# Four quadrants for the samples' new states, and another order of the late stages

## The diff under test

The products that make the samples' new states are put on four 64x64 quadrants of TensorE: samples 0 to 3 still go to bank 2 at the head's own rows, samples 4 to 7 go to bank 7 at the other head's rows. The eviction becomes two of 256 columns, and the store becomes three. The value product and the first residual (r0) are placed in slot 25, u0 in slot 28, and the later stages in other slots.

```diff
-    25: ["invert5a", "samp_r"],
+    25: ["invert5a", "samp_r", "r0"],
     26: ["invert5b", "samp_u"],
-    28: ["samp_out", "r0"],
-    30: ["u0"],
-    31: ["m0"],
-    33: ["r1", "y0", "u1"],
+    28: ["samp_out", "u0"],
+    30: ["m0"],
+    32: ["r1", "y0", "u1"],
     34: ["m1"],
     36: ["r2", "y1", "u2"],
-    37: ["m2"],
-    39: ["r3", "y2", "u3"],
-    40: ["m3", "y3"],
-    42: ["fin"],
-    43: ["mean"],
-    44: ["var"],
+    38: ["m2"],
+    40: ["r3", "y2", "u3"],
+    42: ["m3", "y3"],
+    44: ["fin"],
+    45: ["mean"],
+    47: ["var"],
...
-                sp.dma_start(a["o_rwkv_s"][0, :, bass.ds(2 * p, 2)].rearrange("b h i j -> (h i) b j"), so[:]
+                half = NB // 2
+                sp.dma_start(a["o_rwkv_s"][0, 0:half, bass.ds(2 * p, 2)].rearrange("b h i j -> (h i) b j"), so[:, 0:half, :]
                              ).then_inc(so_saved, 16)
+                for h in range(2):
+                    sp.dma_start(a["o_rwkv_s"][0, half:, bass.ds(2 * p + h, 1)].rearrange("b o i j -> (o i) b j"),
+                                 so[head_rows(1 - h), half:, :]).then_inc(so_saved, 16)
...
-                    for b in range(NB):
-                        for h in range(2):
+                    if not last:
+                        count = apart(one + 1)
+                        pe.wait_ge(ss_ready, count)
+                    near = [(h, bank[2][head_rows(h), :], 0) for h in range(2)]
+                    far = [(h, bank[7][head_rows(1 - h), :], NB // 2) for h in range(2)]
+                    for b in range(NB // 2):
+                        for h, out, first in near + far:
                             rows_h = head_rows(h)
-                            mm(bank[2][rows_h, b * HEAD:(b + 1) * HEAD], ms[rows_h, b, rows_h], dg[rows_h, b, :], b == 0, False)
-                    for h in range(2):
+                            mm(out[:, b * HEAD:(b + 1) * HEAD], ms[rows_h, first + b, rows_h], dg[rows_h, first + b, :], b == 0, False)
+                    for h, out, first in near + far:
                         rows_h = head_rows(h)
-                        done = mm(bank[2][rows_h, :], suv[rows_h, :], bke[rows_h, :, :], False, True)
+                        done = mm(out[:, 0:4 * HEAD], suv[rows_h, :], bke[rows_h, first:first + NB // 2, :], False, True)
                     done.then_inc(so_mm, 1)
...
-                        pe.wait_ge(tn_ready[5], count)
+                        pe.wait_ge(am_ready, count)
...
                     pe.wait_ge(r_read[c], count)
+                    if c == 0:
+                        pe.wait_ge(tn_ready[5], count)
...
-                    if c == 0 and not last:
-                        count = apart(one + 1)
-                        pe.wait_ge(ss_ready, count)
+                    if c == 0:
+                        count = apart(one)
+                        pe.wait_ge(so_ready, count)
...
-                    act.activation(so[:].rearrange("p b j -> p (b j)"), bank[2][:], ACT.Copy).then_inc(so_ready, 1)
+                    act.activation(so[:, 0:NB // 2, :].rearrange("p b j -> p (b j)"), bank[2][:, 0:256], ACT.Copy)
+                    act.activation(so[:, NB // 2:, :].rearrange("p b j -> p (b j)"), bank[7][:, 0:256], ACT.Copy).then_inc(so_ready, 1)
```

More of the change, by code:

```diff
@@ L624, in _ @@
             sp.wait_ge(stored, 16 * 16)
-            sp.wait_ge(so_saved, 16 * KT)
+            sp.wait_ge(so_saved, 48 * KT)
             sp.wait_ge(fin_saved, 32 * KT)
@@ L1326, in _ @@
             act.wait_ge(rga_ready, KT)
-            act.wait_ge(so_saved, 16 * KT)
+            act.wait_ge(so_saved, 48 * KT)
             act.wait_ge(fin_saved, 32 * KT)
@@ L1995, in samples @@
                 if not (isinstance(p, int) and p == 0):
-                    pool.wait_ge(so_saved, 16 * p)
+                    pool.wait_ge(so_saved, 48 * p)
                 pool.tensor_tensor(aex[:], ar[:, :, samp_all].unsqueeze(1).to_broadcast([P, NB, 2, SAMP]),
```

## The computation

```python
def step(S, inp):
    r_t, k_t, v_t, w_t, kk_t, b_t = inp
    sa = jnp.einsum('bhij,bhj->bhi', S, -kk_t)
    S = (S * w_t[:, :, None, :] + sa[..., None] * b_t[:, :, None, :]
         + v_t[..., None] * k_t[:, :, None, :])
    y = jnp.einsum('bhij,bhj->bhi', S, r_t)
    return S, y
...
S_last, y = lax.scan(step, S0.astype(f32), (tm(r_h), tm(k_h), tm(v_h), tm(w_h), tm(kk), tm(b_h)))
y = jnp.moveaxis(y, 0, 1)
mu = jnp.mean(y, axis=-1, keepdims=True)
var = jnp.mean(jnp.square(y - mu), axis=-1, keepdims=True)
```

## Baseline

| | before |
|---|---|
| median of 3 runs | 2558.71 us (2558.49 to 2561.07) |
| profiled execution, its time / its span | 2557.95 us / 2556.2 us |
| granted TensorE clock, mean | 0.993 |
| PE (TensorE matmul) busy | 2496.2 us, 98% |
| PEld (TensorE weight load) busy | 2351.7 us, 92% |
| DVE (VectorE) busy | 1541.4 us, 60% |
| ACT (ScalarE) busy | 1121.2 us, 44% |
| POOL (GpSimd) busy | 62.6 us, 2% |
| chain of work that ended last | PE 88%, DVE 7%, issue 2% |

### Its profile

How to read it: one execution, slowest core, us unless ns; L and a number is a source line. 1 busy time by engine, 2 the same in 40 slices (tenths; PEclk the granted TensorE clock), 3 DMA queues, 4 the chain that set the end, 5 groups by cost and what they waited for, 6 DMA issues and landing times.

```text
span 2556.2 us, 66537 instructions
## 1 busy us (share of the span) xinstructions
PE 2496.2 (98%) x27456; PEld 2351.7 (92%) x27456; DVE 1541.4 (60%) x2797; ACT 1121.2 (44%) x1521; POOL 62.6 (2%) x59
## 2 busy tenths in 40 slices
PE   5999999999999999999999999999999999999997
PEld 4988888888888888888999999999999999999997
DVE  5677777777677777775544566555445444445654
ACT  3445555555554554554433333444334324323333
POOL 0000000000000000000000000000000000000000
PEclk8999999999999999999999999999999999999999
DMA  5634344343434434343667665565655655665654
GB/s 162 157 100 115 101 109 117 100 116 101 113 103 117 114 104 115 99 115 106 179 183 223 187 174 164 165 164 164 168 161 165 172 162 161 172 164 159 169 151 119
DMA packets 700235, 363.65 MB, mean 142 GB/s; under 512 B 43969, under 2 KB 698723, under 8 KB 699363
## 3 DMA queue, kind: packets, MB, share of 16 engines
q1 hardware_dynamic: 700046, 360.70, 52.1%
HBM read 346.07 MB, written 14.59 MB: 141 GB/s over the span
## 4 chain that ended last, share of the span: by engine, by line
PE 88%; DVE 7%; issue 2%; DMA 1%; ACT 1%; SPq 0%; DVEq 0%; ACTq 0%
PE bank L633 87%; DVE wl L1790 2%; PE bank L662 1%; DVE xc L1451 1%; DVE th L1448 1%; DMA raw<-w_in 1%; DVE wl L1445 0%; DVE xc L1454 0%; DVE yc L1451 0%; ACT ysq L1233 0%; DVE nrm L1451 0%; DVE ysq L1448 0%; DMA nsq<-ga_scratch 0%; DVE ue L1576 0%; DVE kp L1454 0%
## 5 line engine op out<-in xcount | busy, mean ns | idle before, releaser
L633 PE MATMUL bank<-xh,wh 128*128 128x288 f32 (+1 forms) x3136 | 991.8, 316 | 17.0 <-DVE xl L1448 7.7
L633 PE MATMUL bank<-xh,wl 128*128 128x288 f32 (+1 forms) x3136 | 929.0, 296 | 1.6 <-issue 1.6
L633 PE MATMUL bank<-xl,wh 128*128 128x288 f32 (+1 forms) x3136 | 929.7, 296 | 0.0
L633 PEld LDWEIGHTS bank<-xh,wh 128*128 128x128 f32 x3136 | 590.9, 188 | 49.1 <-issue 14.0
L1445 DVE TENSOR_TENSOR wl<-raw,wh 128x2048 fp32r<-128x2048 f32 x206 | 472.0, 2291 | 238.3 <-ACT wh L1100 238.2
L633 PEld LDWEIGHTS bank<-xl,wh 128*128 128x128 f32 x3136 | 591.7, 189 | 5.4
L633 PEld LDWEIGHTS bank<-xh,wl 128*128 128x128 f32 x3136 | 591.4, 189 | 1.9 <-issue 1.9
L633 PE MATMUL bank<-sbh,wl 128*128 128x288 f32 x1792 | 534.0, 298 | 0.0
L633 PE MATMUL bank<-sbh,wh 128*128 128x288 f32 x1792 | 529.6, 296 | 2.0 <-DVE wl L1445 2.0
L633 PE MATMUL bank<-sbl,wh 128*128 128x288 f32 x1792 | 529.5, 295 | 0.0
L1100 ACT ACTIVATE wh<-raw 128x2048 fp32r<-128x2048 f32 x206 | 392.6, 1906 | 290.3 <-PE bank L633 276.6
(11 more groups left out here) (298 smaller groups left out, 2394.3 us busy)
## 6 DMA issues: line engine op xcount, KB each, us to landing
raw<-w_in SPq DMA_DIRECT2D x116, 1024.0 KB, 6.2
raw<-w_up SPq DMA_DIRECT2D x64, 1024.0 KB, 6.2
raw<-w_down SPq DMA_DIRECT2D x64, 1024.0 KB, 5.8
raw<-w_rg_o SPq DMA_DIRECT2D x16, 1024.0 KB, 6.0
raw<-w_rw_o SPq DMA_DIRECT2D x16, 1024.0 KB, 6.0
raw<-w_o SPq DMA_DIRECT2D x16, 1024.0 KB, 5.9
raw<-w_ple_gate SPq DMA_DIRECT2D x16, 1024.0 KB, 5.9
s<-state_rwkv SPq DMA_DIRECT2D x32, 128.0 KB, 4.3
```

What stands on the lines that cost most here:

```text
L633: return pe.matmul(out, lhsT, rhs, start=start, stop=stop, skip_group_check=True)
```

## Forecast, written ahead of the run

TensorE, busy 98% of the span, bounds the loop. Waits of 2.8 us minus gains of 1.4 add 1.4 us a step, about 21 us over sixteen steps: likeliest 2577 us, 2553 to 2590 in 8 of 10 cases.

## Measured

About level: a run takes 0.18% less time than it did.

The changed kernel takes 2553.8 us (median of 13 runs, 2551.66 to 2557.58) against 2558.71 us before (13 runs, 2554.73 to 2561.07): a ratio of 0.9982, 95% interval 0.9973 to 0.999. It is 5 us faster, a small gain that the interval separates from none. The profiled run's span is 2555.3 us, near the top of its range, so the two spans (2556.2 before) tell little; the length of a step tells more. By the start of the same product in ten later steps (suv with sam) a step took 68.98 us before (301.68 to 991.46) and takes 68.63 us now (302.73 to 988.99): 0.35 us less, 5.6 us in sixteen steps.

What follows compares the result with a forecast made beforehand.

Steps and rivals of the forecast that it cites:

- r3's eviction behind the gelu: Slot 40 on ScalarE: r3's eviction comes behind gelu eviction and half a cast, so u3 leaves TensorE idle 1.5 us.
- The way to a faster kernel: ScalarE and VectorE reach the moved stages early enough, both waits mostly vanish, kernel ends at 2540 us; faster had 0.17.
- Quadrants: State products and the two 512-column products after them on TensorE: four quadrants nearly halve both, 0.9 us less a step.
- Merging u0: u0 put behind samp_out removes one switch between stages and projections on TensorE, some 0.3 us less a step.
- The ysq wait: Mean and var now lie two slots apart, so TensorE's 0.23 us wait for ysq goes.
- The bonus wait: var moves from slot 44 to 47; its VectorE tail precedes bv, with 1.36 us slack: some 1.3 us waiting before bonus product.

## Looking back

### Why the prediction was wrong

The prediction had four terms for a step: 1.2 us less from quadrants and the merged u0, 0.23 less from the ysq wait, 1.5 more because r3's eviction comes behind the gelu on ScalarE, and 1.3 more because var's tail holds back the bonus product. That made 21 us more. The kernel became 5 us faster.

The stated range, 2553 to 2590 us, holds the measured time only at its edge, on the side of a faster kernel, which had been given a chance of 0.17.

**The step that failed: r3's eviction behind the gelu, 1.5 us of idle TensorE.** r3 is the residual of the prompt's last chunk; ScalarE copies it out of its bank, and TensorE's product u3 reads the copy. The prediction had ScalarE do a gelu and half a cast first, and u3 wait for them. In the changed kernel this costs 0.2 us: the bundle with r3, y2 and u3 takes 1.68 us between the unit matmuls around it (661.93 to 663.61), before it took 1.45:

```profile
663.74 0.29 PE L633 MATMUL bank<-xh,wl 128*128 128x288 f32 x1
...
665.19 0.40 PE L633 MATMUL bank<-xh,wh 128*128 128x288 f32 x1
```

The order on ScalarE is as was said, gelu and half a cast ahead of r3's eviction. But the prediction let the gelu's table load of 1.28 us begin only with the unit's end. It begins right after r2's eviction (657.74), 3.7 us ahead of the gelu (661.47); of the chain only the gelu and the cast are left behind the unit. With a square root put between the wait for the unit and the gelu, so that the load had to follow the unit, u3 waited 1.43 us in 14 of its sixteen times (1.33 in the first, 0.20 in the last), and the kernel took 2599.96 us: the predicted wait needs the load in its place. And there it would have cost more than was said, since the granted clock of TensorE fell behind the wait and took about as much again. The trace before had shown loads of both kinds, one that ran while its data was still being made and one that came only after its unit:

```profile
671.55 1.28 ACT L1236 ACT_TABLE_LOAD   x1
...
672.38 0.46 DVE L1454 TENSOR_SCALAR sd<-bank 128x288 f32<-128x288 f32 x1 [0.19 <-PE bank L633]
...
674.83 1.28 ACT L1251 ACT_TABLE_LOAD   x1 [1.51 <-PE bank L633]
```

The first is the load for var's square root, done at 672.83, while VectorE finished its data at 672.84; the second is a sigmoid's load. What decides between the two is not shown. The gelu's own load at 664.72 in that trace could not tell: its unit was already done (last matmul at 663.74), and ScalarE came to it straight from r3's eviction. The prediction treated it like the sigmoid's. It sized the term wrong by 1.3 us a step, 21 us in sixteen, nearly the whole distance from 2577 to 2553.8. The way to a faster kernel that the prediction named, both waits mostly vanishing at 2540 us, came true by half: this wait went, the one for the bonus product stayed.

The Trainium skill, "ScalarE: Activation LUTs", section "What ACT_TABLE_LOAD costs", gives about 1283 ns for the load, and every load here agrees (1283 ns in all 16 of the gelu's). The page adds about 1380 ns of drain for each switch; in the kernel with the added square root the gelu starts 1.51 us after the start of that root (680.48 to 681.99), with load and all, so the measurement decides against a drain of that size at this place.

**The main cause of the outcome.** Two effects work against each other: the sample products on four quadrants save about 1.0 us a step, and the new order gives some 0.6 back, chiefly because var, now in the last slot, holds the next step's bonus product: its tail on VectorE comes ahead of bv, which that product reads. With the quadrants alone the kernel takes 2546.89 us, ratio 0.9949. With the new order alone it takes 2570.05 us, ratio 1.0039. With the whole change but fin, mean and var one slot earlier it takes 2543.06 us, ratio 0.9937: the wait for bv between 200 and 1150 us falls from 12.0 to 0.3 us.

**Quadrants: right.** Predicted was 0.9 us less; the stretch from the first state product to the product of yts behind them fell from 1.84 us (647.04 to 648.88) to 0.95 (646.16 to 647.11). In the kernel before, that product is this one:

```profile
648.88 0.25 PE L633 MATMUL bank<-cst,yts 64*64 64x32 f32 x4
```

The Trainium skill, "TensorEngine Tiling (Array Packing)", section "Key Properties", says that different tiles can load weights and multiply in parallel; the trace agrees, since the state products went from 0.98 to 0.52 us and the two wide products from 0.86 to 0.43.

**Merging u0: about right.** Predicted was 0.3 us less, with no row named for it, because u0 shares samp_out's slot and one break between the unit's matmuls and a stage goes. Moving r0 made its new place (slot 25) 0.61 us longer, and samp_out with u0 in place of r0 is 1.13 shorter; u0's own break of some 0.57 is gone. That is 1.1 us in all, quadrants included, where 1.2 was said, so the merge itself brought some 0.2.

**The ysq wait: right, but too small.** Predicted was 0.23 us less, because var's product would no longer wait for the squares (ysq) that it sums. From the last unit matmul before var to the second behind it took 1.25 us (671.06 to 672.31) and takes 0.76 (671.05 to 671.81): 0.5 less.

**The bonus wait: right.** 1.3 us was said, from var's tail standing ahead of the next step's bv on VectorE. The profile calls 0.92 us idle, and by the starts the bonus product comes 2.05 us behind the gate products (675.97 to 678.02), where it came 0.97 behind: 1.1 us, and the stretch from the step's first matmul to its pairwise products grew by 1.26 (8.29 to 9.55). The cause is shown by moving fin, mean and var one slot earlier, which took the wait away (12.0 to 0.3 us).

Measured together: 1.1 and 0.5 less, 0.2 and 1.2 more, 0.2 us less a step; the step is 0.35 shorter, and the rest isn't placed.

### What to carry to other kernels

When a stage is moved, follow each of its engines in program order: moving var by three slots took a wait away where its own product stands on TensorE, but used up VectorE's slack at the start of the next step. Price a wait from what really stands behind it: an instruction that needs no data, such as a table load, may already have run while the engine waited, and rows of the same trace may show both cases. And a change with several parts is worth taking apart, since here one slot of the last three stages was worth 10.7 us (2553.8 to 2543.06), more than the 4.9 that the whole change brought.

### What the runs showed of the hardware

A wait of TensorE can cost twice its length. In the kernel with the added square root, behind the wait of 1.43 us for r3's eviction, the granted clock stood at 0.60 and 0.55 for two stretches of 2 us, with matmuls of 288 columns 0.24 us apart, which is the lower of its two levels (1.2 GHz), before it was 1.00 again with matmuls 0.14 us apart; this cost another 1.5 us. It came behind each of the 14 waits of 1.43 us: over the 5 us after them the clock is 0.66. In the first step the wait was 1.33 us, and over the 5 us behind it the clock is 1.00. The wait of 0.92 us for bv, in the changed kernel, left the clock at 1.00 too (stretches from 671 to 678 and from 678 to 684 us). Ahead of the fall TensorE had run at 1.00 with a wait of 0.24 us and then this one. What tells the cases apart was not tried.
